# Bulk transfers issued in the middle of an iteration, and y scaled ahead of the next hT

**Profiler page.** How to read it: one execution, slowest core, us unless ns; L and a number is a source line. 1 busy time by engine, 2 the same in 40 slices (tenths; PEclk the granted TensorE clock), 3 DMA queues, 4 the chain that set the end, 5 groups by cost and what they waited for, 6 DMA issues and landing times.

```text
span 1009.5 us, 23872 instructions; the slowest of 8 cores (973.4 to 1009.5 us)
## 1 busy us (share of the span) xinstructions
PE 770.7 (76%) x8206; PEld 524.3 (52%) x8238; DVE 605.2 (60%) x1157; ACT 486.6 (48%) x918; POOL 312.5 (31%) x404
## 2 busy tenths in 40 slices
PE   2341569798989649459797999999899798989553
PEld 1231357475666526337474757576667465655321
DVE  4899146544757345245756675757676575764743
ACT  2251446453736335145454555556556465645243
POOL 6866012122212405406312122122122454541210
PEclk9755888898979878879888999999899899888777
DMA  9984924245261745935657254222222436250322
GB/s 185 205 193 70 152 35 59 59 96 118 59 142 49 124 96 145 136 78 164 154 148 247 103 156 153 62 91 72 90 64 85 106 98 175 73 138 12 98 61 85
DMA packets 113574, 111.96 MB, mean 111 GB/s; under 512 B 78544, under 2 KB 87648, under 8 KB 112704
## 3 DMA queue, kind: packets, MB, share of 16 engines
q0 software_dynamic: 10128, 33.28, 19.0%
q10 hardware_dynamic: 17056, 55.88, 16.5%
q1 hardware_dynamic: 86272, 21.27, 9.9%
HBM read 97.62 MB, written 38.77 MB: 135 GB/s over the span
## 4 chain that ended last, share of the span: by engine, by line
PE 49%; DMA 17%; DVE 12%; issue 8%; SPq 6%; ACT 6%; POOL 1%; ACTq 1%; DVEq 0%; POOLq 0%
PE P_bank L370 35%; PE Q_bank L370 12%; DMA scr_g<-g 7%; DMA gF<-scr_g 5%; SPq L1082 5%; DMA U<-scr_u 3%; DVE wout L738 3%; DVE xo L1577 1%; ACT ga L1248 1%; POOL rs L1643 1%; DMA xt<-xp 1%; ACT rs L1272 1%; DVE mixT L1552 1%; PE P_bank L413 1%; ACT ga L1296 1%
## 5 line engine op out<-in xcount | busy, mean ns | idle before, releaser
L370 PE MATMUL P_bank<-hT,win 128*128 128x256 bf16 x2432 | 294.9, 278 | 15.4 <-ACT up L1149 7.5
L370 PEld LDWEIGHTS P_bank<-hT,win 128*128 128x128 bf16 x2432 | 235.2, 100 | 57.2 <-issue 19.2
L370 PE MATMUL P_bank<-wout,mixT 128*128 128x512 bf16 x496 | 125.4, 412 | 6.8 <-issue 5.5
L370 PE MATMUL P_bank<-win,hT 128*128 128x512 bf16 (+1 forms) x512 | 108.9, 368 | 0.2 <-issue 0.2
L370 PEld LDWEIGHTS P_bank<-wout,mixT 128*128 128x128 bf16 x512 | 51.6, 105 | 74.0 <-issue 28.4
L1643 POOL TENSOR_TENSOR rs<-rs,sz 128x512 f32<-128x512 f32 x48 | 59.0, 1229 | 94.1 <-ACT rs L1275 89.7
L1587 POOL CAST SbH<-S 128x192 bf16<-128x192 f32 x48 | 17.9, 374 | 200.0 <-DVE S L1395 200.0
L1552 DVE SCALAR_TENSOR_TENSOR mixT<-Q_bank,pp,rs 128x256 bf16<-128x256 f32 x96 | 41.7, 477 | 53.0 <-POOL rs L1643 53.0
L370 PEld LDWEIGHTS P_bank<-win,hT 128*128 128x128 bf16 x512 | 52.6, 107 | 39.9 <-issue 17.9
L1335 DVE TENSOR_TENSOR hT<-P_bank,pp 128x1024 bf16<-128x1024 bf16 x32 | 39.2, 1224 | 54.4 <-PE P_bank L413 54.3
L370 PE MATMUL P_bank<-gF,wgl 128*128 128x256 bf16 x64 | 13.4, 349 | 74.7 <-DMA gF<-scr_g 74.7
(11 more groups left out here) (293 smaller groups left out, 1653.5 us busy)
## 6 DMA issues: line engine op xcount, KB each, us to landing
xo<-xp ACTq DMA_DIRECT2D x16, 512.0 KB, 8.2
y<-xo ACTq DMA_DIRECT2D x16, 512.0 KB, 3.5
xt<-y ACTq DMA_DIRECT2D x16, 512.0 KB, 5.0
xo<-y ACTq DMA_DIRECT2D x16, 512.0 KB, 4.8
yp<-xo ACTq DMA_DIRECT2D x16, 512.0 KB, 4.3
xt<-xp ACTq DMA_DIRECT2D x14, 512.0 KB, 13.7
win<-w_in POOLq DMA_DIRECT2D x9, 512.0 KB, 14.3
win<-wb_in ACTq DMA_DIRECT2D x9, 512.0 KB, 8.9
```

Of the source, the lines that this page charges most:

```text
L370: return pe.matmul(out, lhsT=lhsT, rhs=rhs, start=start, stop=stop, skip_group_check=True)
```

**Timings so far.**

| what | value |
|---|---|
| time, median of 3 runs | 1005.15 us (998.56 to 1007.01) |
| the profiled execution: its time, its span | 1010.5 us, 1009.5 us |
| spans of the 8 cores in it | 973.4 to 1009.5 us (the profile is of core 6) |
| granted TensorE clock, mean of a core | 0.861 to 0.881 of full speed |
| busy: TensorE / VectorE / ScalarE / GpSimd | 76% / 60% / 48% / 31% |
| chain that ended last: PE / DMA / DVE / issue / SyncE's queue / ACT | 49% / 17% / 12% / 8% / 6% / 6% |
| of the chain: scr_g<-g / gF<-scr_g / U<-scr_u | 7% / 5% / 3% |
| casts of layer 1's weights, us from issue to landing | 9.5 (768 KB), 13.8 (512 KB), 24.5 (1024 KB) |

**Reference program.**

```python
def mixer_layer(x, ...):
    h = rmsnorm(x, norm_g)
    qa, fa, ia, za, qb, kb, vb, zb, rb, uc, zc = split(h @ w_in)          # 1024 -> 3216
    o_a = head_rmsnorm(gated_recurrence(silu(qa), k_a, ia, log_f)) * silu(za)   # HGRN2, 6 heads
    o_b = head_rmsnorm(gated_recurrence(qb, kb, vb, log_g)) * silu(zb)          # GLA, 6 heads
    y_c = gelu(s5_ssm(uc))                                                      # S5, 16 groups
    o_c = y_c * sigmoid(y_c @ w_glu + b_glu) * silu(zc)
    return x + concat(o_a, o_b, o_c) @ w_out, states

yp, ys = x_prompt, x_sample
for l in range(2):
    yp = mixer_layer(yp, ...)      # states start at zero
    ys = mixer_layer(ys, ...)      # one token each, states given
y_prompt, y_sample = rmsnorm(yp, final_norm_g), rmsnorm(ys, final_norm_g)
```

**Patch.** The transfers are the same in number and size; what moves is where they stand in the streams.

- ScalarE's queue: `act_xload` (x of block it + 2) moves from behind `act_zz(b, 1)` to ahead of the gates' first SiLU; `act_xo` (the residual) moves from the start of an iteration to the same place in the iteration before; `act_y` (y's store) moves, in layer 0, from behind `act_sq(a, 2)` to behind `act_sq(a, 1)`, and in layer 1 from behind `act_gelu2` to behind `act_sq(a, 2)`.
- ScalarE: `act_ystat` moves from behind `act_sq(a, 2)` to ahead of `act_v(b, 0)`. VectorE: `dve_yfin` moves from behind `dve_mix(a, 1)` to ahead of `dve_hT(x, 0)`.
- GpSimd's queue: the casts of `w_in` are issued behind `pool_states` of iterations 1 to 4 (and, the first, in iteration 0), not at the starts of iterations 1 to 5; those of `w_out` behind `pool_states` of iteration 8, not at the start of iteration 6; they get a semaphore of their own, for which `sp_wout` waits.

```diff
--- before.py
+++ after.py
@@ -244,7 +244,7 @@
 
 
         names = ["kload", "prm0", "prm1", "big0", "big1", "kf", "tmag", "tsin", "tab2", "trot", "kcopy", "w2load", "wgload", "gfload", "tab", "out_r", "out_C", "out_C2", "out_B", "out_T", "tabinB", "tabinC", "tT_in", "tzero",
-                 "w0_rb", "w1_rb", "w0_out", "w1_out", "wcast", "x_in0", "x_in1", "xo_in0", "xo_in1", "y_out0", "y_out1", "state_out",
+                 "w0_rb", "w1_rb", "w0_out", "w1_out", "wcast", "wocast", "x_in0", "x_in1", "xo_in0", "xo_in1", "y_out0", "y_out1", "state_out",
                  "xsq", "xln", "xstat", "xs_rdy", "u_wr", "u_rd", "g_wr", "g_rd",
                  "lnf", "gsp1", "gsp2", "e1h", "e2h", "ega", "hscan", "gscan", "qt_rdy", "kt_rdy",
                  "dcp", "s_st", "s_bf", "s_zero", 
@@ -1088,6 +1088,7 @@
 
         def sp_wout():
             sp.wait_ge(*P.filled("out11", 7))
+            sp.wait_ge(sm["wocast"], 16 * 2)
             for j in range(4):
                 sp.dma_start(out=wout[:, 2 * j:2 * j + 2, :].rearrange("p u c -> p (u c)"),
                              in_=wb_out[:, j * 2048:(j + 1) * 2048]).then_inc(sm["w1_out"], 16)
@@ -1118,14 +1119,15 @@
 
         def pool_weights(k):
 
+            if k == 0:
+                pool.dma_start(out=wb_rb, in_=w_rb[1]).then_inc(sm["wcast"], 16)
             if k < 5:
                 for a in (5 * k, 5 * k + 3):
                     e = a + 3 if a == 5 * k else a + 2
                     pool.dma_start(out=wb_in[a:e], in_=w_in[1, a:e]).then_inc(sm["wcast"], 16)
             else:
-                pool.dma_start(out=wb_rb, in_=w_rb[1]).then_inc(sm["wcast"], 16)
-                pool.dma_start(out=wb_out[:, 0:4096], in_=w_out[1][:, 0:4, :].rearrange("p u c -> p (u c)")).then_inc(sm["wcast"], 16)
-                pool.dma_start(out=wb_out[:, 4096:8192], in_=w_out[1][:, 4:8, :].rearrange("p u c -> p (u c)")).then_inc(sm["wcast"], 16)
+                pool.dma_start(out=wb_out[:, 0:4096], in_=w_out[1][:, 0:4, :].rearrange("p u c -> p (u c)")).then_inc(sm["wocast"], 16)
+                pool.dma_start(out=wb_out[:, 4096:8192], in_=w_out[1][:, 4:8, :].rearrange("p u c -> p (u c)")).then_inc(sm["wocast"], 16)
 
 
         def act_x(x):
@@ -1952,7 +1954,7 @@
             if inb:
                 act_uc(b)
             if it == 7:
-                act.wait_ge(sm["wcast"], 16 * 13)
+                act.wait_ge(sm["wcast"], 16 * 11)
                 act_w("uc", "uc")
                 act_w_rb()
             if ina:
@@ -1966,8 +1968,6 @@
                     act_w("fq", "fq")
             if it == 0:
                 act_xo(0)
-            elif 0 < o < NB:
-                act_xo(o)
             if S6 is not None:
                 act_s_glu(S6)
             if inb:
@@ -2003,6 +2003,10 @@
             if ina:
                 act_sq(a, 0)
                 act_sq(a, 1)
+            if ino and o >= 8:
+                act_ystat(o)
+            elif ino:
+                act_y(o)
             if inb:
                 act_v(b, 0)
             if it == 7:
@@ -2012,8 +2016,6 @@
                 act_rstd(a, 0)
                 act_sq(a, 2)
             if ino and o >= 8:
-                act_ystat(o)
-            elif ino:
                 act_y(o)
             if inb:
                 act_v(b, 1)
@@ -2025,8 +2027,12 @@
                 act_tables(0)
             if it == 7:
                 act_w("v", "v2")
+            if it + 2 < NB:
+                act_xload(it + 2)
             if ina:
                 act_rstd(a, 2)
+            if ino and o + 1 < NB:
+                act_xo(o + 1)
             act.preload_act_table_set("silu_and_others")
             if inb:
                 act_zz(b, 0)
@@ -2035,8 +2041,6 @@
                 act_zz(b, 1)
                 if it == 7:
                     act_w("z1", "zz1")
-            if it + 2 < NB:
-                act_xload(it + 2)
             if ina:
                 act_gelu(a)
             if inb:
@@ -2045,8 +2049,6 @@
                     act_w("z2", "zz2")
             if ina:
                 act_gelu2(a)
-            if ino and o >= 8:
-                act_y(o)
             if S4 is not None:
                 act_s_gelu(S4)
             if inb:
@@ -2109,6 +2111,8 @@
                 dve_s_mix(S8)
             if it == NB + 1:
                 dve_s_fin()
+            if ino and o >= 8:
+                dve_yfin(o)
             if inx:
                 dve_hT(x, 0)
                 dve_x(x, 1)
@@ -2122,8 +2126,6 @@
                 dve_hT(x, 1)
             if ina:
                 dve_mix(a, 1)
-            if ino and o >= 8:
-                dve_yfin(o)
             if ina:
                 dve_mix(a, 2)
                 dve_gelu(a)
@@ -2145,8 +2147,8 @@
             if it == 0:
                 tables_C2(0)
                 pool_wout()
-            if 1 <= it < 7:
-                pool_weights(it - 1)
+            if it == 0:
+                pool_weights(0)
             if S1 == 0:
                 pool_s_x(0)
             if S3 is not None:
@@ -2163,6 +2165,10 @@
                 pool_s_keep()
             if ina:
                 pool_states(a)
+            if 1 <= it < 5:
+                pool_weights(it)
+            if it == 8:
+                pool_weights(5)
             if S4 is not None:
                 pool_s_xn(S4)
             for j, sl in ((0, S5), (2, S6), (4, S7)):
```

**Outcome.** Change in run time: -4.1%.

| | before | changed |
|---|---|---|
| time, median of 4 runs | 1005.31 us | 970.33 us |
| range | 998.56 to 1007.01 | 961.57 to 978.91 |
| ratio, with its 95% interval | | 0.9586 (0.951 to 0.9662) |
| profiled execution, span of the slowest core | 1009.5 us | 960.5 us |
| mean of the 8 cores' spans | 989.1 us | 946.0 us |

The medians are 35 us apart. In some executions of either kernel one die has a lower granted clock and takes longer, as in two of the changed kernel's four (977.28 and 978.91 us): the ratios, and all times, medians and mean spans given from here on, leave such runs out. By the ratio the changed kernel is 4.1% faster, some 42 us.

What follows compares the result with a forecast made beforehand. Bound, where the change acts, by the loop of g through HBM that TensorE waits for; 44 - 8 + 8 - 7 = 37 us off 1005 gives 968 us, 8 times in 10 between 940 and 995.

Steps and rivals of the forecast that it cites:

- this loop: At an iteration's end g goes through HBM (scr_g, then gF); TensorE can't run the next gate product until gF lands.
- The casts: Casts of layer 1's weights beside two g steps: moving them gains 18 us on gF and 26 us on scr_g, 44 us.
- The cost of w_out's casts in iteration 8: w_out's 2 MB may still be under way when g goes out in iteration 8: 8 us given back, an estimate.
- 8 us gained by the scaling and the load of x: Layer 1, ahead of the gelu: y's scaling and x's load leave the stretch, partly hidden; 1 us in each of 8 iterations.
- 7 us lost by the residual's load: xo's load, ahead of the gates' first SiLU, must wait until y is written: 7 us over 14 iterations, half hidden.
- The other side: Waiting for y_out stalls ScalarE 3 us in 14 iterations, casts merely delay other transfers: about 1022 us; slower by over 1%: 0.07.
- The clock: A busier TensorE may be granted less clock; with smaller stalls on other cores, the reason for the wide upper side.

**Why the prediction was right in its time and wrong in two of its terms.**

**The main cause.** The time fell because large transfers no longer run beside the transfers of g (scr_g, its write to HBM, then gF, its load back), for which TensorE waits. About two thirds of the gain come from GpSimd's float32-to-bfloat16 casts of layer 1's weights, the rest from the loads and stores of x, the residual and y, with the scaling of y that moved along. In the kernel before, gF took 20.3 us and, an iteration later, scr_g 28.9 us on the slowest core while casts were in flight, and TensorE waited for gF 58.2 us in the mean of the cores. With the casts moved and nothing else, that wait was 29.6 us and the kernel took 970.84 us instead of 991.97 us (ratio 0.9745, 0.9646 to 0.9844). With the rest of the change as well the wait was 15.0 us and the time 957.90 us. The prediction named this loop and its collision with the casts, and both were so; that the other transfers collide with it too was not in it.

**The total.** 968 us was forecast, 37 us less than before, and 970.33 us was measured; by the medians the gain is 35 us, by the ratio some 42 us. The sum got there with two terms off in opposite directions, so that it came this close is in part luck.

- *The casts: forecast 44 us gained, less 8 us for w_out's, so 36 us net; measured 21 us by the medians, 25 us by the ratio.* The 44 us added up the two worst steps of one core's chain, down to the length of an undisturbed transfer. That core was the worst of the eight: its longest wait for gF was 24.6 us, that of six others 18 to 20 us. And not all of what a step loses is won. In the iteration that gained most, from the gF issue of block 3 to that of block 4, the mean core went from 82.1 to 54.4 us. The following three iterations went from 145.2 to 151.1 us: TensorE was busy 2.3 us longer there and idle 3.6 us longer. With only the casts moved they took 150.6 us; why is not settled.
- *The cost of w_out's casts in iteration 8, forecast at 8 us through g.* It came by another way. They held up y's store (15.6 us to landing), the residual's load waits for that store, and ScalarE's stream stands 7.3 us in front of the SiLU that empties TensorE's banks: TensorE waits 4.7 us on the slowest core, 3.1 to 4.5 us in the mean. With the residual's load put back at the start of an iteration, this wait is gone.
- *The rest of the change: forecast 8 us gained by the scaling and the load of x, 7 us lost by the residual's load, so 1 us gained; measured 13 us by the medians, 11 us by the mean spans, and 14 us (986 against 1000.05 us, on another chip) with the casts left in place.* This was the term that failed. The rows were read for what each step costs in an engine's stream, and not for what the 1 MB transfers of x, residual and y do to the g transfers beside them. With all of them moved but the casts left in place, the wait for gF was 35.9 us instead of 58.2. On core 6, gF of block 3 landed after 11.8 us in that kernel, after 6.6 us with only the casts moved and after 5.2 us with both, instead of 20.3 us. The residual's load was booked as pure loss, and no run shows a loss: with it put back, the wait for gF was 21.3 us instead of 13.8, against 4.5 us less of the wait behind ScalarE's stall, and the kernel took 968.68 to 973.55 us, beside 961.57 and 963.38 us for the changed kernel on another chip. On core 6, gF of block 3 then took 6.6 us, as with only the casts moved. What its move is worth in time stays open.
- *The scaling alone* gave nothing to be seen in the time (1002.96 and 1003.29 us beside 1000.05 us). TensorE waited 3.3 us more for `xs`, the normalised input, in four iterations of layer 1, since on VectorE the step that writes it is now behind 3 us of scaling; the wait for gF fell by 2.4 us and that for another tile of VectorE's, `attH`, by 3 us in the same stretch, and the four iterations took 197.9 us against 199.9. The forecast of 1 us an iteration in layer 1 for the scaling and the load of x together is not borne out by the scaling, which gave half of it in the traces at most; the load of x was not run alone.

**The other side.** The strongest objection was that the wait for y's store would stall ScalarE 3 us in each of 14 iterations, and that the casts would only delay other transfers. (The sum for that case, 1022 us, also takes off 25 us of gain for which it gives no source.) The stall came in one iteration, where the store had to share the DMA engines with w_out's casts: there ScalarE stood 1.3 to 10.6 us for it, by core. On the core that waited most elsewhere, all its other waits for stores of y add up to 4.7 us over the whole kernel, as the store's median to landing is 7.0 us in layer 0 and 2.8 us in layer 1.

**The clock.** The forecast feared that a busier TensorE would be granted less. In the traces the mean grant over a core's span was 0.861 to 0.881 before and 0.875 to 0.893 after. One stretch of idling with a low grant, the 20 us at a mean of 0.58 around 350 us, is gone, which fits. But with only the casts moved one execution had 0.845 to 0.866 and one on another chip 0.875 to 0.893, so the grant also varies for other reasons, and how much of the gain it carries is not shown.

**What to carry to other kernels.**

When a small transfer sits on the critical loop, list every large transfer that is in flight beside it, on whatever queue: here the big ones set its time, and moving them by half an iteration added no bytes. Read their effect from the landing times of all transfers in that stretch, and price a stall over all cores, not from the chain of the slowest. Before chaining a load to a store's landing in an engine's stream, look for the one iteration in which that store runs beside something large.

**What the runs showed of the hardware beyond the forecast.**

- Transfers of 128 KB (gF), 128 KB (scr_u) and 512 KB (xo), issued while 1.25 MB of casts (counted as written) were in flight, all landed after 20 to 21 us, though the sizes differ fourfold and they were on SyncE's queue and ScalarE's, and the casts on GpSimd's. Undisturbed, gF needed 1.96 us. With the casts moved away and the 1 MB of xo still beside them, gF, scr_u and xo again landed together, after 6.4 to 7.4 us.
- The DMA engines are 90% to 93% busy at 139 to 149 GB/s while casts run beside small transfers (344 to 364 and 407 to 436 us of the kernel before), and about fully busy at 221 GB/s in the changed kernel's iteration 8 (511 to 535 us), where w_out's casts run beside loads of tables, y's store and its load. Here the busy share says little of the bytes moved. The Trainium skill (DMA: Bandwidth & Descriptors, section Issuing engines are not separate DMA queues) says that transfers started by ScalarE, SyncE and GpSimd share the same 16 DMA engines; the landing times above agree.
